# A hybrid decoder block on eight cores: x1 transposed by DMA, its totals from sums, a product a slot later, four first groups together

### What does this kernel compute?

```python
p    = x @ W_in                              # columns: q | k | v | B | C | h
attn = sliding_window_gqa(rope(q), rope(k), v, sinks)   # window 128, 16 query heads, 2 kv heads
conv = B * causal_depthwise_conv3(C * h)
x1   = layer_norm(alpha * x + concat(attn, conv) @ W_out)
u    = causal_depthwise_conv3(x1 @ W_up);  a, g = split(u)
out  = layer_norm(alpha * x1 + (silu(a) * g) @ W_down)
# x: (2, 8192, 2048) float32; d_ff 5632; depth 1
```

### Which lines change?

Rows 0 to 5 of x1 are transposed by SyncE's DMA queue, one instruction a row from `xb` straight into `x1T`, and TensorE keeps the halo row and rows 6 and 7. The mean of rows 0 to 5 is taken from totals that the additions of `alpha * x` accumulate, and their variance from a Square on ScalarE, where `bn_stats` did both; the rest of such a row's LayerNorm is done by VectorE after the next row's last addition. In the attention the product with v comes five slots after the scores and no longer four, with one more buffer of `prob` and `probT`. At the start of unit 0 the groups of k, q0, q1 and q2 run side by side in four banks, part by part as x lands, with their four weights loaded ahead of x, and v after all of them. The tables for rotary and the sinks are loaded without waiting for x.

```diff
+    BY_DMA = tuple(range(NB - 2))
...
         xhead = view(base["RX"] + 4, BF16, [KC * 386 + 126])
-        x1T = view(base["RX"], BF16, [KC, MW])
-        XEND = 256 + KC * T * 2
+        x1T = view(base["RX"], BF16, [KC, 16 + T])[:, :, 14:16 + T]
...
+        prob = [za.get(BF16, [512]) for _ in range(5)]
+        probT = [za.get(BF16, [4, 128]) for _ in range(4)]
...
+        x1T_in = [signal("x1T_in%d" % r, 16) for r in range(NB - 2)]
...
 
             return (0, 2) if i == 1 else (2 + (i - 2) * 128, 128)
 
+        TOGETHER = (("k", 0), ("q", 0), ("q", 1), ("q", 2))
+
         def first_order(u):
 
             if u == 0:
-                head = [("k", 0, 0), ("v", 0, 0), ("q", 0, 0), ("k", 0, 1), ("v", 0, 1), ("q", 0, 1), ("q", 1, 0), ("q", 1, 1),
-                        ("k", 0, 2), ("v", 0, 2), ("q", 0, 2), ("q", 1, 2)]
+                head = [TOGETHER[w] + (t,) for t in range(NT) for w in range(len(TOGETHER))] + [("v", 0, t) for t in range(NT)]
             else:
                 head = [(name, j, t) for t in range(NT) for name, j in (("k", 0), ("v", 0), ("q", 0))]
-            return head + [("q", j, t) for j in range(1 if u else 2, 8) for t in range(NT)]
+            return head + [("q", j, t) for j in range(1 if u else len(TOGETHER) - 1, 8) for t in range(NT)]
...
                     groups += [("B", cc - 1, t) for t in range(len(BT[u]))]
-            nslots = len(STEPS[u]) + 4
...
-            for k, r in enumerate(rows[:-2]):
-                if k > 2:
-                    after["wo", last, r] = [("T", 0, rows[k - 3])]
-            after["wo", first, rows[-1]] = [("T", 0, rows[-5])]
-            after["wo", last, rows[-2]] = [("T", 0, rows[-4])]
+            after = {("wo", MIXED[-1], rows[3]): [("T", 0, HALO)]} if HALO in rows else {}
             return [x for item in order for x in [item] + after.get(item, [])]
...
-            order = [("up", 0, 0), ("T", 0, NB - 3), ("up", 1, 0), ("T", 0, NB - 2), ("up", 0, 1), ("T", 0, NB - 1), ("up", 1, 1),
+            order = [("up", 0, 0), ("up", 1, 0), ("up", 0, 1), ("T", 0, NB - 2), ("up", 1, 1), ("T", 0, NB - 1),
                      ("up", 0, 2), ("up", 1, 2), ("scale", 1, 0)]
...
 
-            return key[1] == 2 and r < (NB - 1 if key[0] + 1 < NU else NB - 2)
+            return r < (NB - 1 if key == (0, 2) else NB - 2)
+
+        def last_group(key, r):
+
+            return (key[0], "wo", MIXED[-1], r) if key[1] == 1 else (key[0], "dn", FQ - 1, PAIRS[-1], r)
...
             eng.wait_ge(free[b], k + 1)
 
+        def row_free(eng, u, r):
+
+            k = ROWS[u].index(r)
+            if k >= 4 and ROWS[u][k - 4] in BY_DMA:
+                before = x1T_in[ROWS[u][k - 4]]
+                eng.wait_ge(before.s, before.at(u))
+            elif k >= 4:
+                landed(eng, (u, "x1T", ROWS[u][k - 4], 1))
+
         block = es.enter_context(nc.Block())
 
...
                 ins.then_inc(full[b], 1)
+
+            def together(t):
+
+                tiles_ = [(KT if name == "k" else QT)[0][t] for name, _ in TOGETHER]
+                keys = [(0, "k", t) if name == "k" else (0, "q", j, t) for name, j in TOGETHER]
+                bs = [begin(key) for key in keys]
+                for part in range(4):
+                    pe.wait_ge(x_in[t][part].s, x_in[t][part].at(0))
+                    for b, key, (t0, n) in zip(bs, keys, tiles_):
+                        w = weights(key[:-1])
+                        for kc in range(4 * part, 4 * part + 4):
+                            ins = pe.matmul(ps[:, b, 0:n], w[:, kc, :], columns(0, kc, t0, n), start=(kc == 0), stop=(kc == KC - 1))
+                        if part == 3:
+                            ins.then_inc(full[b], 1)
 
...
+                            pe.wait_ge(x1T_in[r].s, x1T_in[r].at(u))
+                            continue
                         for k in range(2):
...
                 for no, (kind, j, t) in enumerate(first_order(u)):
+                    if u == 0 and no < NT * len(TOGETHER):
+                        if no % len(TOGETHER) == 0:
+                            together(t)
...
                     elif kind == "slot":
-                        if 0 <= a - 3 < ns and queries(STEPS[u][a - 3][1])[1] == 2:
-                            turned(u, a - 3)
+                        if 0 <= a - 4 < ns and queries(STEPS[u][a - 4][1])[1] == 2:
+                            turned(u, a - 4)
                         if a < ns:
                             if a == 0:
                                 taken(pe, (u, "v", len(VG[u]) - 1))
                             if STEPS[u][a][1] == STEPS[u][0][1]:
                                 pe.wait_ge(rot.s, rot.at((u, "q", 2 * STEPS[u][a][0] + 1, len(QT[u]) - 1)))
                             scores(u, a)
-                        if 0 <= a - 4 < ns:
-                            weighted(u, a - 4)
+                        if 0 <= a - 5 < ns:
+                            weighted(u, a - 5)
                     elif kind != "tap":
                         t0, n = (BT if kind == "B" else CT)[u][t]
...
-                    act.activation(out=squares, in_=z[:, r, :], func=AF.Square, bias=mv[:, r, 0:1], scale=-1.0, accum_out=mv[:, r, 1:2]).then_inc(
+                    if key[1] == 2:
+                        act.wait_ge(gain_in.s, gain_in.at(u))
+                    else:
+                        row_free(act, u, r)
+                    dump = squares if key[1] == 2 else xb[ROWS[u].index(r) % 4]
+                    act.activation(out=dump, in_=z[:, r, :], func=AF.Square, bias=mv[:, r, 0:1], scale=-1.0, accum_out=mv[:, r, 1:2]).then_inc(
                         squared.s, squared.up((key, r)))
...
                             exps(u, a)
-                        if 0 <= a - 4 < ns:
-                            attn_out(u, a - 4)
+                        if 0 <= a - 5 < ns:
...
                 if summed(key, r):
-                    taken(dve, (u, "dn", FQ - 1, PAIRS[-1], r))
-                    n = len(groups(u, FQ - 1))
+                    taken(dve, last_group(key, r))
+                    n = len(MIXED if key[1] == 1 else groups(u, FQ - 1))
...
                 nr = 2 if r == HALO else 128
-                if k >= 4:
-                    landed(dve, (u, "x1T", ROWS[u][k - 4], 1))
...
                             probabilities(u, a - 1)
-                        if 0 <= a - 3 < ns:
-                            split(u, a - 3)
+                        if 0 <= a - 4 < ns:
...
                     dve.wait_ge(lnp_in[i].s, lnp_in[i].at((u, 1)))
-                key = (u, 1)
+                key, pending = (u, 1), []
+
+                def finish_row(r):
+                    gain(u, key, r)
+                    bf16_row(u, key, r)
...
                         dve.wait_ge(z_in[i].s, z_in[i].at(u))
-                    dve.scalar_tensor_tensor(out=zrow(r)[:, c0:c0 + w], in0=src, scalar=c.alpha, in1=ps[0:nr, b, 0:w], op0=ALU.mult,
-                                             op1=ALU.add).then_inc(free[b], 1)
-                    statistics(u, key, r, n, (u, "wo", n, r))
+                    if summed(key, r):
+                        i = MIXED.index(n)
+                        dve.scalar_tensor_tensor(out=zrow(r)[:, c0:c0 + w], in0=src, scalar=c.alpha, in1=ps[0:nr, b, 0:w], op0=ALU.mult,
+                                                 op1=ALU.add, accum_out=part[:, r, i:i + 1]).then_inc(free[b], 1)
+                    else:
+                        dve.scalar_tensor_tensor(out=zrow(r)[:, c0:c0 + w], in0=src, scalar=c.alpha, in1=ps[0:nr, b, 0:w], op0=ALU.mult,
+                                                 op1=ALU.add).then_inc(free[b], 1)
+                        statistics(u, key, r, n, (u, "wo", n, r))
                     if n == MIXED[-1]:
                         moments(u, key, r)
-                        gain(u, key, r)
-                        bf16_row(u, key, r)
+                    if pending and (n == MIXED[-1] or r == NB - 1) and n in MIXED[-2:]:
+                        finish_row(pending.pop())
+                    if n == MIXED[-1] and summed(key, r):
+                        pending.append(r)
+                    elif n == MIXED[-1]:
+                        finish_row(r)
...
 
-            for t, weights_first in enumerate((1, 2, 1)):
-                for _ in range(weights_first):
+            for _ in TOGETHER:
+                load_next()
+            for t in range(NT):
+                if t == NT - 1:
                     load_next()
...
                     sp.wait_ge(h_done.s, h_done.at((u - 1, FCH - 1)))
-                else:
-                    for i in range(4):
-                        sp.wait_ge(x_in[0][i].s, x_in[0][i].at(0))
                 sp.dma_start(out=cosT[0:32, :], in_=cos_d[u]).then_inc(tab_in[0].s, tab_in[0].up(u))
                 sp.dma_start(out=sinT[32:64, :], in_=sin_d[u]).then_inc(tab_in[1].s, tab_in[1].up(u))
                 if u == 0:
```

(74 more changed lines are left out.)

### Where does the old version spend its time?

One profiled execution on the slowest core, in us unless ns is written; L12 is line 12 of the kernel. 1 busy time (PEld: TensorE's weight loads), 2 busy tenths in 40 slices (PEclk: granted clock), 3 DMA queues, 4 the chain that ended last, 5 costly groups with the idle time before them and its releaser, 6 DMA issues.

```text
span 2688.0 us, 47913 instructions; the slowest of 8 cores (2676.6 to 2688.0 us)
## 1 busy us (share of the span) xinstructions
PE 2633.3 (98%) x17632; PEld 1632.1 (61%) x17632; DVE 1490.0 (55%) x1961; ACT 769.6 (29%) x1783; POOL 544.1 (20%) x607
## 2 busy tenths in 40 slices
PE   6999999999999999999999999999999999999997
PEld 4665675664665566466756667566556646655653
DVE  1576558873454355345464773778535534543556
ACT  3654303330221022022276551143112202201224
POOL 2454300330100100010154451024111000001104
PEclk9999999999999999999999999999999999999999
DMA  9655653443543543354786547263354345435543
GB/s 161 128 89 66 120 133 64 80 95 73 93 73 55 102 77 59 75 95 80 131 219 119 89 80 179 49 116 68 86 107 73 59 76 94 69 65 95 89 76 126
DMA packets 100644, 254.17 MB, mean 95 GB/s; under 512 B 42178, under 2 KB 46402, under 8 KB 95426
## 3 DMA queue, kind: packets, MB, share of 16 engines
q0 software_dynamic: 50832, 199.95, 43.1%
q1 hardware_dynamic: 49588, 51.17, 6.8%
HBM read 425.85 MB, written 16.78 MB: 165 GB/s over the span
## 4 chain that ended last, share of the span: by engine, by line
PE 89%; DMA 4%; ACT 2%; issue 2%; DVE 2%; POOL 1%; DVEq 0%; SPq 0%; ACTq 0%; POOLq 0%
PE ps L531 45%; PE ps L702 17%; PE ps L539 11%; PE ps L668 8%; PE ps L692 5%; DMA arena<-arena 2%; ACT arena L717 1%; DMA arena<-w_up 1%; DMA arena<-sinks 1%; DMA arena<-x 1%; ACT arena L728 1%; PE ps L696 0%; PE ps L579 0%; PE ps L552 0%; PE ps L593 0%
## 5 line engine op out<-in xcount | busy, mean ns | idle before, releaser
L531 PE MATMUL ps<-arena 128*128 128x342 bf16 x8448 | 1229.3, 307 | 0.7 <-DMA arena<-w_up 0.5
L531 PEld LDWEIGHTS ps<-arena 128*128 128x128 bf16 x8448 | 815.6, 97 | 413.2 <-issue 2.9
L792 ACT ACTIVATE arena<-ps 128x342 f32<-128x342 f32 x528 | 236.7, 453 | 1174.8 <-PE ps L531 1174.5
L539 PE MATMUL ps<-arena 128*128 128x384 bf16 (+4 forms) x3168 | 482.4, 311 | 24.9 <-DMA arena<-x 21.9
L702 PE MATMUL ps<-arena 128*128 128x512 bf16 (+1 forms) x2288 | 467.0, 367 | 0.0
L539 PEld LDWEIGHTS ps<-arena 128*128 128x128 bf16 x3168 | 304.8, 98 | 186.2 <-issue 43.7
L1115 DVE TENSOR_SCALAR arena<-arena 128x1024 f32<-128x1024 f32 x176 | 132.2, 751 | 453.7 <-ACT arena L792 450.9
L702 PEld LDWEIGHTS ps<-arena 128*128 128x128 bf16 x2288 | 223.8, 98 | 241.8 <-issue 0.5
L1185 POOL DMA_DIRECT2D arena<-w_up x176 | 112.4, 644 | 924.1 <-PE ps L531 568.3
L668 PE MATMUL ps<-arena 128*128 128x256 bf16 (+3 forms) x1632 | 239.4, 308 | 0.7 <-ACT arena L782 0.5
L1118 DVE SCALAR_TENSOR_TENSOR arena<-arena 128x1024 f32<-128x1024 f32 x176 | 226.1, 1285 | 18.7 <-DVE arena L1115 0.5
(11 more groups left out here) (92 smaller groups left out, 1507.5 us busy)
## 6 DMA issues: line engine op xcount, KB each, us to landing
arena<-w_up POOLq DMA_DIRECT2D x176, 512.0 KB, 6.5
arena<-w_down POOLq DMA_DIRECT2D x64, 704.0 KB, 6.9
arena<-w_in POOLq DMA_DIRECT2D x68, 512.0 KB, 7.3
arena<-w_out POOLq DMA_DIRECT2D x16, 1024.0 KB, 9.7
out<-arena SPq DMA_DIRECT2D x15, 1024.0 KB, 4.3
arena<-xtm SPq DMA_DIRECT2D x6, 2048.0 KB, 34.5
arena<-ln SPq DMA_DIRECT2D x8, 1024.0 KB, 9.3
arena<-x POOLq DMA_DIRECT2D x16, 384.0 KB, 23.0
```

The source lines that it names most:

```text
L531: ins = pe.matmul(ps[:, b, 0:n], w[:, kc, :], src[:, kc, t0:t0 + n], start=(kc == 0), stop=(kc == KC - 1))
L539: ins = pe.matmul(ps[:, b, 0:n], w[:, kc, :], columns(u, kc, t0, n), start=(kc == 0), stop=(kc == KC - 1))
L792: act.activation(out=ubuf[:, 2 * (ch % 2) + h, t0:t0 + n], in_=ps[:, b, 0:n], func=AF.Copy).then_inc(free[b], 1)
```

### How fast was the old version?

| what | value |
|---|---|
| median of 3 runs | 2828.11 us (2689.7, 2828.11, 3163.04) |
| profiled execution, time | 2689.57 us |
| profiled execution, span of the slowest core (of all) | 2688.0 us (2676.6 to 2688.0) |
| mean granted clock of TensorE, all cores | 0.995 to 0.997 |
| PE busy | 2633.3 us, 98% |
| DVE, ACT, POOL busy | 1490.0, 769.6, 544.1 us |
| PE busy in 0 to 60 us of the span | 35.17 us, DMA share 1.00 |
| PE busy in 110 to 317 us (attention of unit 0) | 196.43 us, DMA share 0.58 |
| PE busy in 317 to 467 us (output projection of unit 0) | 149.18 us, DMA share 0.51 |
| last of the x loads of unit 0 | issued at 9.5 us, the longest took 43.5 us to landing |
| TensorE's transposes of x1 (L593) | 272, of which 256 of 128x128 |

### What happened to the run time?

New time over old: 1.0098, so slower.

The changed kernel took 2717.01 and 2717.08 us, the kernel before 2687.75 and 2689.7 us: the ratio is 1.0098, with a 95% interval of 1.0078 to 1.0119, so it is some 1% slower. Executions in which the cores of one die show a lower granted clock (here 2980.34 and 3184.8 us of the changed kernel) are left out of all times, medians and ratios of this text. The range of the prediction, 2664 to 2692 us, doesn't hold 2717 us.

The account below looks back on a forecast made before the run. TensorE was taken to bound the kernel, busy 2633.3 of 2688.0 us. Savings of 3 (start), 7 (attention) and 1.5 us (output projection), about 12 us, gave 2677 us, range 2664 to 2692 us.

Parts of the forecast that it names:

- The step that failed: Output projection: a row's DMA transpose takes about 5.6 us of the engines, one or two beside w_up loads: some 2 us later per unit.
- strongest way to the other side: Rows' transposes crowd w_up loads: w_up and row 5 6 us late per unit, x's last part 4 us later: 2695 us.
- The transposes taken off TensorE: Output projection: twelve rows lose transposes, 10.7 us at most; the w_up load hides all but three rows a unit, 2.7 us.
- The attention, 7 us forecast: Attention: four waits for the divided transposes, 7.0 us, go with one more slot: 7 us saved.
- The start, 3 us forecast: Start of unit 0: four weights ahead of x, four groups per part, v left for the end: 3 us saved, not 20.
- net gain of 1 to 2 us: Output projection, both units together: transposes taken off TensorE less the delay of w_up loads, 1 to 2 us saved.

### Why was the prediction wrong?

- **The main cause: DMA transposes of x1 that meet the w_up loads.** A row's transpose by DMA takes 4.2 to 4.8 us to landing where nothing else is under way, and rows 0 to 3 of each unit do so. Row 5 of unit 0 was issued 6.4 us after the first four w_up loads and took 26.0 us; in unit 1 row 4 took 30.1 us, and row 5, issued behind it only when SyncE came free, 11.7 us. `up` needs both rows for its second third of columns. TensorE stood 11.5 and 11.9 us there, 23.4 us in all. From the output projection's first matmul to w_down's first one the slowest core lost 14.4 us in unit 0 and 16.6 in unit 1. With rows 4 and 5 alone put back on TensorE the kernel took 2681.83 us, 0.9953 of the kernel before in place of 1.0098. By the median of the eight cores the same stretch of unit 0 took 289.0 us before the change, 303.0 us with it and 289.1 us with rows 4 and 5 put back. With a bank wait of 8 us (below), which that run also loses, this is the whole turn from faster to slower.

  The changed kernel's two views of this: the transposes' line between 434 and 460 us (the one instruction of row 5, durations in ns), and the DMA between 432 and 459 us (packets, MB, share of the 16 engines).

```profile
L1386 SPq DMA_TRANSPOSE arena<-arena x1: 21897/21897/21897, 432.4 to 432.4; - x1
...
DMA to landing us min/median/max: 26.0/26.0/26.0
```

```profile
q0 software_dynamic: 1101, 3.99, 86.6%
q1 hardware_dynamic: 2082, 0.52, 12.9%
...
arena<-w_up POOLq DMA_DIRECT2D x4, 512.0 KB, 19.6
arena<-arena SPq DMA_TRANSPOSE x1, 26.0
```

  Row 5's transpose is 2,082 packets for 0.52 MB and needs 12.9% of 27 us, 3.5 us of the engines. It isn't large, but it is served slowly, and its issue alone holds SyncE's queue for 21.9 us. The DMA view of two stretches within this one shows how: from 437 to 456 us, while the loads are in flight, and from 456 to 458.5 us, when they end.

```profile
q0 software_dynamic: 874, 3.17, 95.5%
q1 hardware_dynamic: 872, 0.22, 9.0%
```

```profile
q1 hardware_dynamic: 1208, 0.30, 71.0%
q0 software_dynamic: 21, 0.04, 7.5%
```

  Beside the loads the two queues move about the same number of packets, 874 and 872 (793 and 952 from 1757 to 1775 us in unit 1). But a packet of w_up (q0) lands some 3.6 KB and one of the transpose (q1) some 0.25 KB, so the transpose gets 9.0% of the DMA time. More than half of its packets, 1,208, go through in the last 2.5 us. With the w_up loads held back until row 5 had landed, the same transpose took 4.3 us. That settles that the loads beside it are the cause. It doesn't make holding them back a cure: the kernel so changed took 2713.80 us, as TensorE then stood 26.6 us waiting for w_up.

  The Trainium skill, DMA: Bandwidth & Descriptors, section Queues, rings and completion order, says that a DMA engine goes round the queues that have work for it and changes at packet boundaries. The trace agrees, with 872 packets of the transpose beside 874 of the loads from 437 to 456 us.

- **The step that failed.** The prediction saw this meeting and priced it by engine time: a row takes about 5.6 us of the DMA engines, so w_up comes some 2 us later in each unit. The engine time was even less, 3.5 us (3.0 us where nothing was beside it: 34.2% of 35 us for four rows). TensorE's waits for w_up did grow by 7.6 us in both units together, where 4 were counted; but with rows 4 and 5 put back they were still 5.3 us, so most of that has another source. What failed is whose delay it is. It was put on the loads; but the transpose of row 5 was late by 22 us, and in unit 1 row 4 held up the issue of row 5 as well. TensorE's wait for a late transpose, 23.4 us in both units, was put at nothing in the sum. The prediction's strongest way to the other side had w_up and row 5 come 6 us late in each unit and x 4 us late, for a total of 2695 us: the right mechanism, with row 5's delay at a quarter of its size.

- **A cause that was not seen: the turn of the PSUM banks, 7.8 us.** The prediction had no term for this. The groups draw their eight banks in turn. Twelve fewer draws in unit 0 (two for each of six rows) shift all later ones by four. The second group of v in unit 1 now draws bank 2 instead of bank 6, and bank 2 is held by a q group that waits for VectorE's rotary step, which stands behind the last LayerNorm rows of unit 0. The changed kernel's timeline of VectorE and TensorE there (start, duration, engine, line; idle before):

```profile
1381.41 6.86 DVE L1031 SCALAR_TENSOR_TENSOR arena<-arena 128x2048 f32<-128x2048 f32 x3
1388.19 0.42 DVE L950 TENSOR_TENSOR arena<-ps,arena 128x256 f32<-128x256 f32 x1
...
1389.42 5.16 PE L658 MATMUL ps<-arena 128*128 128x128 bf16 x48 [8.21 <-DVE arena L950]
```

  The kernel before has the same group of v after 0.59 us idle:

```profile
1379.53 2.84 PE L625 MATMUL ps<-arena 128*128 128x128 bf16 x48 [0.59 <-DVE arena L985]
```

  With four turns added there and nothing else, the changed kernel fell from 2717 to 2710.78 us (from 1.0098 to 1.0063 of the kernel before), and the 8.2 us wait went.

- **A second one: the order of the first `up` groups, 2.2 us a unit.** Row 7's transpose now stands directly ahead of a group that reads it, and TensorE waits for ScalarE's copy out of PSUM: 4.3 us in the changed kernel, 4.1 us still with all rows on TensorE. The kernel before has no such wait. This was read from the traces and not tried alone.

- **The transposes taken off TensorE.** The forecast counted only three rows a unit at 0.89 us each, 5.3 us in both units, as a w_up load hides the others. With rows 0 to 3 alone by DMA the kernel took 2681.83 us and with all rows on TensorE 2687.56 us, so 5.7 us (4.0 us by the ratios) of the 7.1 us that eight transposes take came back, about what was counted.

- **The attention, 7 us forecast.** In the slowest core it was 7.4 us, and the wait for the divided transposes fell from 7.0 to 1.1 us. But the page shows only that core, and it had the longest wait of the eight, which ranged from 0.6 to 7.0 us in the kernel before. The attention of unit 0 took its cores 197.6 to 207.7 us; with the product a slot later all cores took 200.3 to 200.5 us. So the slowest core gained 7.4 us, the median 2.7 us, and the three fastest cores lost 1 to 3 us. The later product was not tried alone, so what it gave in the kernel's time stays open.

- **The start, 3 us forecast.** The first scores start 3.9 us earlier by the median of the cores (4.5 in the slowest); in the four other kernels with this start it is 2.0 to 3.0 us. TensorE waits more for x now, 25.6 us in place of 21.9, most of it 23.2 us in front of the first part, behind four weights; but then it works through with four groups at a time. The size came out about as forecast.

In all, the start and the attention gained 11.9 us in the slowest cores and 6.4 us by the median of the cores, where 10 us were forecast. Against this stand 31.0 us lost in the two output projection stages, where the forecast had a net gain of 1 to 2 us, and 7.8 us at the start of unit 1, where it had nothing.

### What carries over to other kernels?

Don't price a DMA of many small packets by its share of the engines' time when bulk loads are in flight beside it and something waits for it: here 3.5 us of engine time became 26.0 us to landing. Look which transfers will be in flight between its issue and its landing, and move to DMA only what lands before them; here rows 0 to 3 paid, and rows 4 and 5 cost more than all gains. When groups draw buffers in turn, adding or taking away draws moves every later group to another buffer; check what holds the ones that groups at a busy seam now draw. And read a wait of the slowest core in other cores too before it is counted as a gain.

### What did the runs show of the hardware that was not expected?

- A DMA transpose of a 128x2048 bf16 tile from SBUF to SBUF landed in 4.2 to 5.0 us alone and in 7.9 to 30.1 us beside casting weight loads of 512 KB each, where it moved about one packet for each of theirs. Four of them alone between 395 and 430 us, with rows 0 to 3 by DMA:

```profile
q1 hardware_dynamic: 8320, 2.10, 34.2%
...
arena<-arena SPq DMA_TRANSPOSE x4, 4.3
```

- The instruction itself then holds its issuing queue: 21.9 us for row 5 of unit 0 and 20.0 us for row 4 of unit 1 instead of 1.5 to 2.9 us. In unit 1 row 5 was ready at 1759.8 us and its transpose was issued only at 1772.3 us. The transposes' line between 1753 and 1775 us:

```profile
L1386 SPq DMA_TRANSPOSE arena<-arena x2: 9668/14822/19977, 1752.2 to 1772.3; - x2
...
DMA to landing us min/median/max: 11.7/20.9/30.1
```

- A stop of 11.5 us costs more than its length. Windows of the changed kernel, each with PE, PEld, DVE, ACT and POOL busy, then the granted clock and the DMA share:

```profile
447.00:459.00 12.00, 0.55 (x5) 0.21 (x3) 0.00 (x0) 0.46 (x1) 0.00 (x0) 0.72 0.96 165
459.00:466.00 7.00, 7.00 (x45) 4.37 (x45) 0.00 (x0) 0.91 (x3) 0.00 (x0) 0.75 0.00 0
466.00:475.00 9.00, 6.69 (x61) 4.74 (x59) 0.00 (x0) 5.01 (x8) 0.00 (x0) 1.00 0.01 2
```

  The clock that TensorE was granted fell with the idle stretch, to a mean of 0.72 of 2.4 GHz and 0.75 in the 7 us behind it, so partly at the lower level of 1.2 GHz: the same 32 matmuls took 6.53 us there and 4.81 us at the full clock, 1.7 us more, and in unit 1 7.68 us, 2.9 us more. The 3.5 us wait for w_up ahead of 435.8 us did it too: the granted clock was 0.77 in the 6.0 us behind it.
